# Moving the second one-hots of every odd group of tokens from VectorE to GpSimd, between row requests made in parts of a head

## What was changed

For odd groups GpSimd writes `hot2` by four `tensor_scalar` operations, one per token, where VectorE wrote it for every group by one `tensor_tensor` over four tokens. `hot2_ready` becomes two semaphores, one for each parity. GpSimd's program interleaves these groups with the row requests: the first head's u requests are made in two halves with groups 1 and 3 between them, then groups 5 to 13, then the head's 16 v requests, then the odd groups of the head, with the next head's u requests in four batches of four at q = 5, 8, 11 and 14.

```diff
-        hot2_ready = sem("hot2_ready")
+        hot2_ready = [sem(f"hot2_ready{i}") for i in range(2)]
...
+        def second_hots(engine, w):
+            t, o = w * QUAD, w % (OH // QUAD) * QUAD
+            shape = [P, QUAD, NK]
+            engine.wait_ge(hot_used, t + QUAD)
+            if w % 2 == 0:
+                engine.tensor_tensor(hot2[:, o:o + QUAD, :], keys[:, :].unsqueeze(1).to_broadcast(shape),
+                                     by_pair[:, 1, t:t + QUAD].unsqueeze(2).to_broadcast(shape), ALU.is_equal
+                                     ).then_inc(hot2_ready[0], 1)
+            else:
+                for q in range(QUAD):
+                    last = engine.tensor_scalar(hot2[:, o + q, :], keys[:, :], by_pair[:, 1, t + q:t + q + 1], None,
+                                                ALU.is_equal)
+                last.then_inc(hot2_ready[1], 1)
...
             for n in range(FIRST, CARRIED):
-                ga.stage(pool, n, n % 2)
-                ring.issue(pool, ring.u, n, n % 2)
+                if n == FIRST:
+                    ga.stage(pool, n, n % 2)
+                if n == FIRST:
+                    ring.issue(pool, ring.u, n, n % 2, range(0, ga.width))
+                    pool.wait_ge(keys_ready, 1)
+                    pool.wait_ge(by_pair_ready, NDENSE)
+                    for w in (1, 3):
+                        second_hots(pool, w)
+                    ring.issue(pool, ring.u, n, n % 2, range(ga.width, TOPK))
+                    for w in range(5, QUADS_AHEAD, 2):
+                        second_hots(pool, w)
                 ring.issue(pool, ring.v, n, n % 2)
-            pool.tensor_copy(ring.wanted[:, 0, :], experts[:, 2, 0:TOPK]).then_inc(ring.staged, 1)
-            pool.wait_ge(ring.staged, CARRIED + 1)
-            ring.issue(pool, ring.u, CARRIED, 0)
+                more = n < CARRIED - 1
+                if more:
+                    ga.stage(pool, n + 1, (n + 1) % 2)
+                else:
+                    pool.tensor_copy(ring.wanted[:, 0, :], experts[:, 2, 0:TOPK]).then_inc(ring.staged, 1)
+                    pool.wait_ge(ring.staged, CARRIED + 1)
+                for q in range(QUADS[n - FIRST]):
+                    w = QUADS_AHEAD + sum(QUADS[:n - FIRST]) + q
+                    if w % 2 == 1:
+                        second_hots(pool, w)
+                    if q - 2 in COMBINE_AFTER:
+                        k = COMBINE_AFTER.index(q - 2)
+                        ring.issue(pool, ring.u, n + 1, (n + 1) % 2 if more else 0, range(4 * k, 4 * k + 4))
...
-                        pe.wait_ge(hot2_ready, w + 1)
+                        pe.wait_ge(hot2_ready[w % 2], w // 2 + 1)
...
-                shape = [P, QUAD, NK]
-                dve.wait_ge(hot_used, t + QUAD)
-                dve.tensor_tensor(hot2[:, o:o + QUAD, :], keys[:, :].unsqueeze(1).to_broadcast(shape),
-                                  by_pair[:, 1, t:t + QUAD].unsqueeze(2).to_broadcast(shape), ALU.is_equal
-                                  ).then_inc(hot2_ready, 1)
+                if w % 2 == 0:
+                    second_hots(dve, w)
+                else:
+                    dve.wait_ge(hot_used, t + QUAD)
```

## The program it belongs to

```python
def apply_block(args):
    hb, eb, gb = args                       # tokens, expert indices, gates
    u = expert_u[eb]
    act = jax.nn.gelu(jnp.einsum('thkd,td->thk', u, hb)) * gb
    return jnp.einsum('thk,thkd->td', act, expert_v[eb])
```

## Where the time went without the edit

| | us |
|---|---|
| median of three runs | 3077.48 |
| lowest, highest | 3076.99, 3085.79 |
| the profiled execution's own time | 3078.75 |
| its span in the trace | 3077.0 |
| first and last matmul of the one-hots (L1693) | 1368.7, 1577.9 |
| VectorE busy over the span | 2280.9 (74%) |
| GpSimd busy over the span | 1843.3 (60%) |
| TensorE matmuls busy over the span | 2498.5 (81%) |

### Its profile

One profiled execution on the slowest core, in us unless ns is written; L12 is line 12 of the kernel. 1 busy time (PEld: TensorE's weight loads), 2 busy tenths in 40 slices (PEclk: granted clock), 3 DMA queues, 4 the chain that ended last, 5 costly groups with the idle time before them and its releaser, 6 DMA issues. The chain is left out here.

```text
span 3077.0 us, 35994 instructions
## 1 busy us (share of the span) xinstructions
PE 2498.5 (81%) x10823; PEld 1480.0 (48%) x10823; DVE 2280.9 (74%) x5272; ACT 618.6 (20%) x1137; POOL 1843.3 (60%) x1831
## 2 busy tenths in 40 slices
PE   6678988485566566636569999999999999999994
PEld 1455655284344343415445555555555555555552
DVE  0389998458898888979877676776767677676766
ACT  1212212211222212125431111111111111111113
POOL 0447757107777767765517566666666666666661
PEclk9889999687688777868889999999999999999997
DMA  9510003129999999988889999999999999999993
GB/s 324 217 63 0 0 0 150 48 64 334 384 371 377 377 391 368 373 323 308 321 315 395 369 410 410 371 410 368 410 369 411 409 370 410 372 410 368 410 407 141
DMA packets 286724, 948.45 MB, mean 308 GB/s; under 512 B 29741, under 2 KB 67169, under 8 KB 283032
## 3 DMA queue, kind: packets, MB, share of 16 engines
q0 software_dynamic: 184320, 671.17, 56.3%
q1 hardware_dynamic: 102296, 275.94, 23.5%
HBM read 904.25 MB, written 42.75 MB: 308 GB/s over the span
## 5 line engine op out<-in xcount | busy, mean ns | idle before, releaser
L926 POOL DMA_INDIRECT slots<-in_expert_v,wanted x640 | 786.4, 1229 | 384.6 <-DVE dots_d L934 175.1
L926 POOL DMA_INDIRECT slots<-in_expert_u,wanted x640 | 716.3, 1119 | 385.6 <-issue 179.3
L934 DVE CUSTOM_DVE_ANT_0 slots<-slots,h 128x1024 f32<-128x1024 f32 x640 | 750.6, 1225 | 77.9 <-DMA slots<-in_expert_u,wanted 59.3
L1896 PE MATMUL s_dense_ps<-early,uT 128*128 128x384 f32 x2048 | 683.5, 487 | 0.0
L1905 PE MATMUL y_dense_ps<-early,coef_dense 128*128 128x512 f32 x1536 | 680.6, 592 | 1.7 <-DVE coef_dense L1960 1.6
L969 DVE SCALAR_TENSOR_TENSOR y_all<-slots,coef_d,y_all 128x1024 f32<-128x1024 f32 x384 | 495.5, 1290 | 31.1 <-DVE coef_dense L1960 14.5
L1896 PEld LDWEIGHTS s_dense_ps<-early,uT 128*128 128x128 f32 x2048 | 380.2, 191 | 238.8 <-issue 2.2
L1905 PEld LDWEIGHTS y_dense_ps<-early,coef_dense 128*128 128x128 f32 x1536 | 281.9, 190 | 309.1 <-issue 306.1
L1078 PE MATMUL y_ps<-slots,diag 128*32 128x512 f32 x1024 | 192.3, 900 | 224.5 <-DMA slots<-in_expert_v,wanted 153.6
L1854 ACT COPY uT<-uT_ps 128x512 f32<-128x512 f32 x256 | 149.3, 583 | 642.4 <-PE uT_ps L1888 642.4
L1960 DVE TENSOR_TENSOR coef_dense<-act_sb,g_tile 128x384 f32<-128x384 f32 x128 | 73.8, 576 | 247.3 <-ACT act_sb L1864 247.3
(11 more groups left out here) (205 smaller groups left out, 2180.3 us busy)
## 6 DMA issues: line engine op xcount, KB each, us to landing
early<-in_expert_u SPq DMA_DIRECT2D x128, 512.0 KB, 9.0
early<-in_expert_v SPq DMA_DIRECT2D x128, 512.0 KB, 7.2
g_tile<-table_scratch SPq DMA_DIRECT2D x64, 384.0 KB, 9.8
w_out_sb<-in_w_ada SPq DMA_DIRECT2D x8, 2048.0 KB, 8.6
table_scratch<-early SPq DMA_DIRECT2D x2, 6144.0 KB, 19.3
table_scratch<-part SPq DMA_DIRECT2D x2, 6144.0 KB, 19.0
slots<-in_expert_u,wanted POOLq DMA_INDIRECT x640, 9.1
slots<-in_expert_v,wanted POOLq DMA_INDIRECT x640, 8.6
```

Source lines behind the costliest of these rows:

```text
L926: pool.indirect_dma_start(self.slots[:, j, :], None, table, bass.IndirectOffsetOnAxis(ap=self.wanted[:, p, j:j + 1], axis=0)).then_inc(sel ...
L934: dve.tensor_tensor_reduce(out=slot, in0=slot, in1=h, scale=1.0, scalar=0.0, op0=ALU.mult, op1=ALU.add, accum_out=dots[:, j:j + 1]).then_i ...
L1896: ins = pe.matmul(s_ps[:, :], uT[:, s % 2, t, :], hT[:, t, :], start=(t == 0), stop=(t == DT - 1))
```

## Measured

The edit cost 3.0% of the run time.

The changed kernel took 3172.28 us (median of four, 3168.55 to 3175.78) against 3078.13 us for the kernel before beside it: ratio 1.0298, 95% interval 1.0285 to 1.0311, 94 us slower. Nearly all of it lies in the table stage. The two profiled executions lie 97 us apart, 93.9 of them between these marks.

What follows compares the result with a forecast made beforehand. The prediction took a loop of GpSimd's comparisons and TensorE's matmuls, plus row requests in GpSimd's queue, to bound the table stage: 22 + 31 + 9 + 18 - 4 = 76 us, giving 3153 us, range 3115 to 3188 us.

Steps and rivals of the forecast that it cites:

- round trips of the pairs: Table stage: four GpSimd operations and one TensorE quad loop in 3.7 us per pair, 0.45 us more than before, 22 us.
- eight batches of four u requests: GpSimd's queue between odd groups: 5.2 us per batch, of which 1.3 us hides under the matmuls, so 31 us.
- eight u requests, first head: GpSimd's queue between groups 3 and 5: these row requests cost 9 us.
- v requests after the dots, twice: After each head's dots, group 15 or its like waits for GpSimd's request backlog, perhaps 9 us, twice: 18 us.
- waits of before that go: Table stage: some 4 us of VectorE's present waits disappear, counted as -4 us.
- the loop GpSimd, TensorE, GpSimd: Odd groups' buffer half: GpSimd writes only after TensorE has used the odd group before; 3.7 us per pair.
- the stages behind the table start later by as much: Stores and dense stage behind the table start later by the same 76 us; nothing gives it back.
- strongest way to the other side: Table stage: comparisons about 0.3 us each, requests and backlog hidden, VectorE's 29 us back, 3055 us; chance of faster 0.05.

## Looking back

### Why the prediction was right in direction and short by 19 us

The main cause of the 94 us: the odd groups' second one-hots became a serial step on GpSimd, of which there are two parts. With one buffer for odd groups, comparing and TensorE's reading take turns; and in GpSimd's queue the comparisons stand behind the row requests. With a second buffer for the odd groups the changed kernel lost 48 us instead of 94 (3129.0 us beside 3081.1 us of the kernel before, where it had been 3172.3 beside 3078.1). With VectorE making all one-hots, and the requests in their new order, the time was 3082.9 us beside the same 3081.1. With two buffers, but only the 25 odd groups that have no request among them on GpSimd, it was 3079.7 us. So GpSimd's comparisons are the whole cost, nearly half of it through the single buffer, and the rest in the 23 groups that share GpSimd's queue with the requests.

The forecast was a sum of five terms, 76 us. Here they stand as forecast and as the timelines show them. A pair is an odd group and the even one behind it, and a period is the time from one odd group's comparisons to the next one's. The period of 4.30 us was measured in 17 plain pairs and is taken for all 47, so the first and second measured terms are partly worked out.

| term | forecast, us | measured, us | from |
|---|---|---|---|
| round trips of the pairs | +22 | +49 | 47 periods of 4.30 in place of 3.25 |
| eight batches of four u requests | +31 | +32 | 7 pairs took 46.4 and 45.6, 7 times 4.30 is 30.1 |
| eight u requests, first head | +9 | +10 | 1378.81 to 1392.80, less 4.30 |
| v requests after the dots, twice | +18 | +22 | 1430.10 to 1441.32, 1537.64 to 1548.15 |
| waits of before that go | -4 | -17 | groups took 172.9 before, 48 times 3.25 is 156 |
| sum | +76 | +96 | stage: +93.9 |

- That the loop GpSimd, TensorE, GpSimd sets the pace and is longer than VectorE's 3.25 us per pair was right. Its size was the step that failed: 3.7 us per pair was forecast, 4.30 us measured, and the term of 22 us came to 49. Two things were missed.
- The first is the comparisons themselves. They take 2.35 us for four where VectorE stands still, as reckoned (2.4), but mostly 2.75 to 2.81 us beside VectorE's one-hots: 0.36 us per pair above the forecast, 17 us in all. Two pages of the Trainium skill bear on this. GPSIMD Engine Reference, section 1 (Specifications), has GpSimd's SBUF interfaces contend with VectorE instructions that have two SBUF inputs or run in a two-port mode, and SBUF — State Buffer, section Terms, calls the shared port pair exclusive for a whole instruction. The trace agrees as far as times go: four comparisons took 6.15 us while VectorE ran the second head's dots, which have two SBUF inputs, and VectorE's second one-hots for an even group, one operation of 0.68 us with two SBUF inputs, run beside each odd group's comparisons. No run took that operation away alone.
- The second is TensorE's clock. In its plain stretches the loop is 4.08 us where TensorE's quad runs at full clock (2.4 GHz; granted 1.00 from 1605.20 to 1606.56) and up to 5.06 us where the granted clock is the lower level (1.2 GHz; 0.50 from 1613.60 to 1615.76), at which a quad ends about 0.9 us later. The forecast took the quad's time at full clock, 1.31 us; the kernel before was granted 0.92 of its clock in groups 44 to 95. TensorE, made to wait for each odd group, was granted 0.74 there. TensorE is inside the loop, so its lower clock makes the loop longer: on average 0.22 us per pair, 10 us in all (4.30 less 4.08, 47 times).
- The requests in the queue were sized well: 1.24 us each with VectorE idle where 1.3 were reckoned, their batches partly hidden under TensorE's quad. That the rows would queue ahead of the comparisons, and VectorE wait behind them after the dots, was right as well.
- The waits of the kernel before that the change does away with were undersized, 4 us for 17. One of them, 10.14 us in the second head, was not seen: VectorE waited for the combine of the second head and that for v rows still on their way. That is luck: it made up 13 of the 27 us by which the first term was short.
- The forecast had the stages behind the table start later by as much, with nothing to give it back, and that held. From the last copy of the table to the dense stage's first work the two kernels take the same 19 us.
- The forecast's strongest way to the other side, comparisons of 0.3 us and requests hidden in slack, which would have made the kernel faster, did not happen: one comparison takes 0.60 us (median of 192), and the requests were hidden for about as long as the quad.

The row of the 10.14 us wait in the kernel before, TensorE's timeline, and the row of VectorE behind it:

```profile
1512.24 3.64 PE L1078 MATMUL y_ps<-slots,diag 128*32 128x512 f32 x16 [7.76 <-DMA slots<-in_expert_v,wanted]
...
1517.28 0.69 DVE L1723 TENSOR_TENSOR hot<-keys,by_pair 128x512 f32<-128x512 f32 x1 [10.14 <-PE table_ps L1693]
```

In the changed kernel no combine waits for rows. Before, a 6 MB store of the table was issued at 1489.73, ahead of the last v request of this head (1491.30); afterwards the store comes at 1558.83, and the last v request at 1546.91. The other kernels show the same: with VectorE making all one-hots, and with only the late groups on GpSimd (one buffer, two buffers), the store is issued ahead of the last v request and the combine waits 8.55, 10.12 and 8.75 us; the changed kernel with two buffers issues it behind (1535.52 after 1526.30) and does not wait. That the store held up the rows is argued from this order and was not tested.

What stays open: how the loss that is left with two buffers (48 us) splits between the u batches, the v requests and GpSimd's waits for the combine, 17.1 us there, since no run took one of them away alone; and whether the move gains at all once comparisons and requests are apart. The best case measured, 25 late groups with two buffers, took 3079.7 us beside 3081.1 us, about a tenth of a per cent (interval 0.01 to 0.21).

### What to carry to other kernels

Work moved to an idle engine has to be priced as a loop, not as busy time: add the engine's own time, the consumer's time and the handover for as many buffers as there are. With one buffer per parity 0.6 us taken from VectorE became 1.05 us lost per pair; with two it became 0.41 us gained in plain pairs (3.25 less 2.84). An engine that also issues transfers is not idle where the requests bunch up, and a wait behind them stops everyone: here 11 us twice. If those requests wait in turn for the consumer, as the u requests did for the combine, that wait is in the loop too. The runs point to letting it take over only where its queue is empty, which was not run by itself. And take the consumer's time at the clock that it will be granted when it has to wait.

### What the runs showed of the hardware that was not expected

- GpSimd's tensor_scalar is_equal on 128x128 float32 took 590 ns at least, 601 in the median, and up to 2530 ns beside VectorE's dots. Four take 2.35 us alone and 2.85 us in the steady stretch with two buffers, where VectorE never stops.
- One indirect request costs GpSimd 0.94 us and 0.30 us to the next while VectorE is idle. Beside the dots many take 1.97 to 1.99 us, others 0.94 us there too.
- TensorE did the same work in groups 44 to 95 (480 matmul records each) in 73.2 us of busy time before and 79.7 us after, at a granted clock of 0.92 and 0.74. What differs ahead of the lower clock is that TensorE stood idle between its quads, 1.30 and 2.06 us in the rows of the changed kernel against 0.32 to 0.37 us in plain stretches before. No run took that apart.
